# Loading the chunks of x in pairs, and the first weight block in six pieces, in an eight-core encoder layer

## The edit

Each half of x now has its own place of four chunks that lie side by side (`stg_own`, `stg_oth`). The first four own chunks load one by one as before; from then on one request brings two chunks, 8 KB of each partition in place of 4 KB, and is requested when both chunks that lay there have been read by ScalarE and VectorE. Both chunks of a pair are announced by one semaphore (`d_pair`), so the first can be read when the second has landed too. The requests for the other half stand behind the odd chunks in SyncE's program. The first weight block comes in pieces of 1, 1, 2, 4, 4 and 4 chunks in place of 1, 1, 2, 2, 2, 2, 2, 2 and 2; the first three are requested at once, the others when 2, 5 and 9 chunks have their gain.

```diff
-WK_AT = [0, 1, 2, 4, 6, 8, 10, 12, 14, 16]
+WK_AT = [0, 1, 2, 4, 8, 12, 16]
+
+WK_BEHIND = [0, 0, 0, 2, 5, 9]
 WV_AT = [0, 2, 4, 8, 12, 16]
...
-        stg = [at(R_F + 16384 + i * 4 * NOWN, 4 * NOWN) for i in range(3)] + [at(o + 16384, 4 * NOWN)]
+        stg_own = at(R_F + 32768 - 16 * NOWN, 16 * NOWN)
+        stg_oth = at(R_F + 16384, 16384)
+        xsq3 = at(o + 16384, 2180, BF16)
         o += 16384 + 4 * NOWN
-        xsq = [at(o + i * 2180, 2180, BF16) for i in range(3)] + [at(R_F + 16384 + 12 * NOWN, 2180, BF16)]
+        xsq = [at(o + i * 2180, 2180, BF16) for i in range(3)] + [xsq3]
...
-        d_wk = [sem(f"d_wk{i}") for i in range(9)]
+        d_pair = [sem(f"d_pair{i}") for i in range(2)]
+        d_wk = [sem(f"d_wk{i}") for i in range(6)]
...
+        def x_chunk(n):
+
+            i = n % 4
+            return stg_own[:, i * NOWN:(i + 1) * NOWN] if n < 16 else stg_oth[:, i * 1024:(i + 1) * 1024]
+
+        def x_landed(n):
+
+            return (d_stg[n], 16) if n < 4 else (d_pair[n // 2 % 2], 16 * (n // 4))
...
             def square_own(k):
-                e.wait_ge(d_stg[k % 4], 16 * (k // 4 + 1))
+                e.wait_ge(*x_landed(k))
...
-                e.activation(xsq[k % 4][:, 0:NOWN], stg[k % 4], AF.Square).then_inc(s_sq, 1)
+                e.activation(xsq[k % 4][:, 0:NOWN], x_chunk(k), AF.Square).then_inc(s_sq, 1)
 
             def square_oth(k):
-                e.wait_ge(d_stg[k % 4], 16 * (k // 4 + 5))
+                e.wait_ge(*x_landed(16 + k))
                 e.wait_ge(s_xst, 16 + k - 3)
-                e.activation(xsq[k % 4][:, 0:1024], stg[k % 4][:, 0:1024], AF.Square).then_inc(s_sq, 1)
+                e.activation(xsq[k % 4][:, 0:1024], x_chunk(16 + k), AF.Square).then_inc(s_sq, 1)
...
-            for i in range(9):
-                if i >= 4:
-                    e.wait_ge(s_xcv, WK_AT[i] - 4)
+            for i in range(6):
+                if WK_BEHIND[i]:
+                    e.wait_ge(s_xcv, WK_BEHIND[i])
                 piece(3, 0, WK_AT[i], WK_AT[i + 1], d_wk[i])
...
-            for k in range(4, 16):
-                e.wait_ge(s_sq, k - 3)
-                e.wait_ge(s_xcv, k - 3)
-                e.dma_start(out=stg[k % 4], in_=xo_d[:, k * NOWN:(k + 1) * NOWN]).then_inc(d_stg[k % 4], 16)
+            for m in range(2, 8):
+                e.wait_ge(s_sq, 2 * m - 2)
+                e.wait_ge(s_xcv, 2 * m - 2)
+                i = m % 2
+                e.dma_start(out=stg_own[:, 2 * i * NOWN:(2 * i + 2) * NOWN],
+                            in_=xo_d[:, 2 * m * NOWN:(2 * m + 2) * NOWN]).then_inc(d_pair[i], 16)
...
-            def other(k):
-                e.wait_ge(s_sq, 13 + k)
-                e.wait_ge(s_xcv, 13 + k)
-                e.dma_start(out=stg[k % 4][:, 0:1024], in_=xr_d[:, k * 1024:(k + 1) * 1024]).then_inc(d_stg[k % 4], 16)
+            def other(m):
+
+                n = max(2 * m + 14, 16)
+                e.wait_ge(s_sq, n)
+                e.wait_ge(s_xcv, n)
+                i = m % 2
+                e.dma_start(out=stg_oth[:, i * 2048:(i + 1) * 2048],
+                            in_=xr_d[:, m * 2048:(m + 1) * 2048]).then_inc(d_pair[i], 16)
...
                 if what == ("post", 7):
-                    for k in range(4):
-                        other(k)
+                    for m in range(2):
+                        other(m)
...
                 for k in OTH_AFTER.get(what, ()):
-                    if k + 4 < 16:
-                        other(k + 4)
+                    if k % 2 and k + 4 < 16:
+                        other((k + 3) // 2)
```

More of the change, by code:

```diff
@@ L1154, in _ @@
             for k in (1, 3):
-                e.dma_start(out=stg[k], in_=xo_d[:, k * NOWN:(k + 1) * NOWN]).then_inc(d_stg[k], 16)
+                e.dma_start(out=x_chunk(k), in_=xo_d[:, k * NOWN:(k + 1) * NOWN]).then_inc(d_stg[k], 16)
             def square_own(k):
-                e.wait_ge(d_stg[k % 4], 16 * (k // 4 + 1))
+                e.wait_ge(*x_landed(k))
                 if k < 4:
@@ L1432, in gain @@
             def gain(own, k):
-                e.wait_ge(d_stg[k % 4], 16 * (k // 4 + (1 if own else 5)))
+                n = k if own else 16 + k
+                e.wait_ge(*x_landed(n))
                 if own:
-                    e.tensor_scalar(uO[:, k, :], stg[k % 4], g1T[:, k:k + 1], None, ALU.mult).then_inc(s_xcv, 1)
+                    e.tensor_scalar(uO[:, k, :], x_chunk(n), g1T[:, k:k + 1], None, ALU.mult).then_inc(s_xcv, 1)
                 else:
-                    e.tensor_scalar(uR[:, k, :], stg[k % 4][:, 0:1024], g1T[:, k:k + 1], None,
+                    e.tensor_scalar(uR[:, k, :], x_chunk(n), g1T[:, k:k + 1], None,
                                     ALU.mult).then_inc(s_xcv, 1)
```

## What the kernel has to compute

```python
def rmsnorm(x, g):
    xf = x.astype(jnp.float32)
    xf = xf * lax.rsqrt(jnp.mean(xf * xf, axis=-1, keepdims=True) + EPS)
    return xf.astype(x.dtype) * g
...
        u = rmsnorm(h, norm1_g[l])
        proj = jnp.einsum('bsd,de->bse', u, w_in[l])               # (B, S, IN_WIDTH)
        # q, k with their own norms and axial rotary; v; f for the Fourier group
...
        a_out = rmsnorm(attention_group(q, k, v), attn_out_g[l])
        f_out = rmsnorm(fourier_group(f, w_fmix[l]), fourier_out_g[l])
        mix = jnp.concatenate([a_out, f_out], axis=-1)            # (B, S, MIX_WIDTH)
        h = h + jnp.einsum('bse,ed->bsd', mix, w_out[l])
        # then a gated MLP with a depthwise conv, and a final norm
```

## Where the time went without the edit

| | before |
|---|---|
| median of 3 runs | 1448.29 us (1447.51 to 1450.64) |
| profiled execution, its own time | 1447.69 us |
| its span on the slowest core | 1446.2 us (cores 1439.9 to 1446.2) |
| TensorE matmul busy | 1386.8 us (96%) |
| VectorE busy | 1007.6 us (70%) |
| ScalarE busy | 531.0 us (37%) |
| DMA engines, first four fortieths of the span, busy tenths | 8, 9, 8, 6 |
| TensorE, first four fortieths, busy tenths | 4, 7, 9, 9 |

### Profiler output for the unedited kernel

The page is one execution under the profiler, slowest core; times in us unless marked ns, Lnnn a source line. Parts: engine busy times, 40 slices in busy tenths (PEclk is TensorE's granted clock), DMA queues, the critical chain, the costliest instruction groups (busy, mean ns, idle before and its releaser), DMA issues.

```text
span 1446.2 us, 29175 instructions; the slowest of 8 cores (1439.9 to 1446.2 us)
## 1 busy us (share of the span) xinstructions
PE 1386.8 (96%) x10883; PEld 950.7 (66%) x10883; DVE 1007.6 (70%) x1655; ACT 531.0 (37%) x977; POOL 99.9 (7%) x149
## 2 busy tenths in 40 slices
PE   4799999999999999999999999999999999999996
PEld 2344444577669667877777777777777777777745
DVE  2258377644655558688988877777787777777777
ACT  3357451489882322232232222222222222222244
POOL 1212120000000000000000000000000000000000
PEclk9999999999999999999999999999999999999999
DMA  8986314202308601444444443344444334453436
GB/s 212 184 188 204 76 34 97 53 8 62 87 4 209 112 1 30 74 83 86 74 81 88 88 85 72 75 79 88 89 88 87 73 72 77 88 102 67 76 76 222
DMA packets 45485, 132.00 MB, mean 91 GB/s; under 512 B 4641, under 2 KB 13858, under 8 KB 45218
## 3 DMA queue, kind: packets, MB, share of 16 engines
q0 software_dynamic: 25200, 90.45, 34.9%
q1 hardware_dynamic: 19858, 38.63, 8.5%
q10 hardware_dynamic: 288, 1.05, 0.2%
HBM read 212.16 MB, written 8.39 MB: 153 GB/s over the span
## 4 chain that ended last, share of the span: by engine, by line
PE 82%; DVE 7%; DMA 6%; issue 3%; ACT 2%; POOL 0%; DVEq 0%; SPq 0%; ACTq 0%; POOLq 0%
PE psum L1025 33%; PE psum L1041 17%; PE psum L641 8%; PE psum L971 5%; PE psum L728 4%; PE psum L708 3%; PE psum L1017 3%; DMA arena<-xT_own 3%; PE psum L1092 3%; PE psum L897 2%; DMA arena<-rope 1%; DMA arena<-win 1%; PE psum L766 1%; DVE arena L1696 1%; PE psum L600 1%
## 5 line engine op out<-in xcount | busy, mean ns | idle before, releaser
L1025 PE MATMUL psum<-arena 128*128 128x258 bf16 x4480 | 526.6, 273 | 6.2 <-DVE arena L1825 5.5
L1025 PEld LDWEIGHTS psum<-arena 128*128 128x128 bf16 x4480 | 435.6, 97 | 105.6 <-issue 10.4
L1041 PE MATMUL psum<-arena 128*128 128x512 bf16 x1152 | 274.5, 379 | 0.0
L1346 ACT ACTIVATE arena<-arena 128x512 f32<-128x512 f32 x120 | 98.0, 817 | 424.6 <-DVE arena L1833 205.4
L641 PE MATMUL psum<-arena 128*128 128x512 bf16 (+1 forms) x864 | 192.5, 379 | 0.5 <-DMA arena<-win 0.5
L1041 PEld LDWEIGHTS psum<-arena 128*128 128x128 bf16 x1152 | 112.2, 97 | 103.0
L641 PEld LDWEIGHTS psum<-arena 128*128 128x128 bf16 (+1 forms) x864 | 81.8, 97 | 94.0 <-issue 0.9
L1278 ACT ACTIVATE arena<-psum 128x1024 bf16<-128x1024 f32 x128 | 129.4, 1024 | 20.8 <-PE psum L708 14.8
L1782 DVE TENSOR_TENSOR arena<-psum,arena 128x512 f32<-128x512 f32 x160 | 109.7, 686 | 18.9 <-PE psum L1041 18.9
L1765 DVE SCALAR_TENSOR_TENSOR arena<-arena 128x512 f32<-128x512 f32 x120 | 89.5, 746 | 36.8 <-ACT arena L1346 36.8
L1351 ACT ACTIVATE arena<-arena 128x512 f32<-128x512 f32 x88 | 54.9, 624 | 121.1 <-DVE arena L1768 121.1
(11 more groups left out here) (167 smaller groups left out, 1440.8 us busy)
## 6 DMA issues: line engine op xcount, KB each, us to landing
arena<-wup POOLq DMA_DIRECT2D x44, 1024.0 KB, 8.6
arena<-wdn POOLq DMA_DIRECT2D x32, 512.0 KB, 9.8
arena<-xT_nat SPq DMA_DIRECT2D x16, 513.0 KB, 9.7
arena<-win POOLq DMA_DIRECT2D x4, 2048.0 KB, 21.8
arena<-xT_oth SPq DMA_DIRECT2D x16, 512.0 KB, 5.0
arena<-wout POOLq DMA_DIRECT2D x4, 2048.0 KB, 21.6
arena<-xT_own SPq DMA_DIRECT2D x14, 513.0 KB, 9.6
arena<-rope SPq DMA_DIRECT2D x34, 128.0 KB, 4.3
```

The lines of the kernel that those rows point to most:

```text
L1025: m = e.matmul(group(g)[:, h, :], weights[:, k, :], tokens[:, k, 256 * h:256 * h + 258], start=first and k == 0, stop=last and k == 7, ski ...
L1041: m = e.matmul(ps(6 + n % 2), w[:, j, c0:c0 + 128], actT[:, act_slot(cbase + j), t0:t0 + 512], start=j == 0, stop=j == nch - 1)
L1346: e.activation(quad_dst(quad), quad_src(c, quad)[:, :, 1:257], AF.Identity, bias=cb[:, ch:ch + 1], scale=cw[:, 3 * ch + 1:3 * ch + 2]).the ...
```

## On the chip

New time over old: 1.0092, so slower.

The changed kernel took 1462.49 us (median of 4 runs, 1460.01 to 1463.69) where the kernel before took 1448.64 us (1447.51 to 1450.64): a ratio of 1.0092, 95% interval 1.0074 to 1.0109, so 13.9 us slower by the medians. 1447.5 us had been forecast, at most 1451.5. Executions that were disturbed as a whole (1500 us and above, in the kernel before too) are left out of every ratio here.

A forecast was written before the change was run, and what follows sets the result against it. Loading was taken to bound the kernel until about 57 us, then a chain to a weight load TensorE awaits. First stage -1.5 us, second +1.3 us, sum -0.2 us; leaning towards the packets gave 1447.5 us, range 1443.5 to 1451.5 us.

The forecast's parts named there:

- The later pairs of the second stage cost ScalarE its lead, mostly not VectorE's time: 0.3 us.: Other half of x: later pairs, requested only when both earlier chunks are consumed, eat ScalarE's lead; counted as +0.3 us.
- second stage: Loading and processing the other half of x: predicted +1.3 us, from a later first load and later pair requests.
- The weight load that held the chain of the kernel before for 17.68 us: Other half of x: TensorE waits for this load, reached from the first chunk through ScalarE, VectorE and the rope load.
- The first load of the second stage lands about 1 us later.: Start of the other half: the first load becomes a pair, 1.7 us more transfer, counted as 1 us given VectorE's slack.
- The strongest way to the other side: two or three waits of 1.7 us, 1452 us.: Other half: ScalarE loses its lead at every pair, VectorE and TensorE wait; 1452 us; slower by over 0.2%: chance 0.24.
- Half as many packets save 1 us.: Own half's loading: pairs remove 768 packets on the hardware queue; 1 us saved, assumed between bounds of 0 and 6.5 us.
- With the other pair under way the engines stay fed, and at the end two chunks are left in place of three: -1.5 us for the first stage.: Own half: one fewer final matmul group saves 1.5 us, fewer packets 1 us, late pair landing gives back 1 us.
- first stage: Loading the own half of x under the weights, until about 57 us: predicted -1.5 us.

## Review

### Why the prediction was wrong

**The main cause.** The loss lies in the other half of x, between about 100 and 165 us. A pair of chunks is requested when both chunks in its place have been read, so its first chunk is requested later than before (on the slowest cores chunk 4 at 114.8 us in place of 107.9, chunk 12 at 142.3 in place of 133.8), and it can be used only when the second has landed too. The squares of each chunk then come late, and their sum stands in TensorE's program between two projection tiles, so TensorE stops. With only the other half in pairs the kernel lost 0.74% (0.56 to 0.92); with only the other half put back to single chunks the changed kernel took 1449.76 us beside 1447.22 us of the one before, 0.2% by the medians. With the pairs, TensorE on the slowest core waited 1.97, 2.07, 2.11 and 5.72 us for squares, and behind two of these waits the granted clock fell to the lower level and a tile took 5.3 us in place of 3.6.

**What made it so large.** The longest wait is a collision. GpSimd requests a 2 MB weight block behind its rotary tables and a certain tile, at 139 to 140 us on the slowest cores, and in the kernel before the last chunks of x had been requested by then (133.8 to 139.1 us), on every core by a margin of 0.1 to 1.5 us. The late pairs were requested at 142.3 and 145.9 us instead, shared the DMA engines with the weights and took 15.1 us (median) to land; with the last four chunks requested singly they took 5.7 us, no core waited half a us or more there, and the loss was 0.55% in place of 0.92%. How far behind the weights the pairs went out decided how dear it was: in the profiled executions of the changed kernel and of the one with only the other half in pairs, both last pairs went out behind the weights on 14 cores; on nine the first of them was 1.3 us behind, they took 7.8 to 10.0 us (median of the two) and TensorE waited 3.4 us at most; on five it was 1.9 to 3.4 us behind, they took 12.0 to 15.8 us and TensorE waited 2.8 to 7.2 us. The late request by itself, with a transfer and a semaphore for every chunk, cost 0.33% (0.16 to 0.50), and on the slowest core of the execution that was profiled its chunks took a median of 16.8 us to land beside the weights. The other part of the other half's 0.74% is the difference, about 0.41%, and came with the pair as one transfer. The Trainium skill (DMA: Bandwidth & Descriptors, section on queues, rings and completion order) states that a DMA engine takes turns between the queues that have work for it; the 15.1 us against 5.7 us agree with that.

Point by point:

- **"The later pairs of the second stage cost ScalarE its lead, mostly not VectorE's time: 0.3 us."** This is the step that failed. It looked at VectorE, and the one who waited was TensorE, behind ScalarE. In the kernel before, TensorE on the slowest core already waited 0.91 us for a square at 111.6 us (on five of the eight cores 0.4 to 2.0 us): there was no lead to use up there. The stage cost about 10.7 us (0.74% of 1447 us), not the 1.3 us that were counted for it.
- **The weight load that held the chain of the kernel before for 17.68 us.** The prediction read it as something that comes later by as much as VectorE does. It did not ask what the last requests of x would meet when they come later themselves. That is the missing term, 5.4 us by the runs (changed kernel less the one with the last four chunks single, loosely known).
- **"The first load of the second stage lands about 1 us later."** Right: it held the chain 6.37 us in place of 5.42, and TensorE's first wait for squares grew by as much, from 0.91 to 1.97 us.
- **"The strongest way to the other side: two or three waits of 1.7 us, 1452 us."** The mechanism is the one that came, and it was left outside the range of 1443.5 to 1451.5 us. It was sized without the collision and without the clock that TensorE lost after two of the waits (1.7 and 1.8 us).
- **"Half as many packets save 1 us."** Not borne out. The queue's share of the engines' time in the first 60 us fell from 44.6 to 42.1% on the slowest cores (1.5 us over 16 engines), but with only the own half in pairs, and as many packets gone, it was 44.0% as a mean of eight cores, beside 43.6% in a kernel that kept them all. The Trainium skill (DMA: Bandwidth & Descriptors, section Bandwidth) advises to batch DMAs to 1 MiB and more, from loads issued by GpSimd; with loads of 1 MB in place of 0.5 MB on SyncE's queue the kernel here became slower, and no run shows that the engines' time fell by them.
- **"With the other pair under way the engines stay fed, and at the end two chunks are left in place of three: -1.5 us for the first stage."** Wrong in sign. With only the own half in pairs the kernel lost 0.21% (0.10 to 0.32), 3 us: the tile behind the first block began 2 to 3 us later as a mean of eight cores (56.0 us, beside 53.0 to 54.0 us in the three kernels that load the own half chunk by chunk). And the engines were not fed. In the changed kernel, and in the three others with six weight pieces, the pairs bunch together. VectorE's rows for the own half in the kernel after (start us, us, in brackets the idle time before):

```profile
25.74 1.42 DVE L1451 TENSOR_SCALAR arena<-arena 128x1026 bf16<-128x1026 f32 x2 [9.08 <-DMA arena<-xT_own]
28.00 1.42 DVE L1451 TENSOR_SCALAR arena<-arena 128x1026 bf16<-128x1026 f32 x2 [0.83 <-DMA arena<-xT_own]
37.38 1.42 DVE L1451 TENSOR_SCALAR arena<-arena 128x1026 bf16<-128x1026 f32 x2 [7.96 <-DMA arena<-xT_own]
39.83 1.42 DVE L1451 TENSOR_SCALAR arena<-arena 128x1026 bf16<-128x1026 f32 x2 [1.03 <-DMA arena<-xT_own]
49.01 1.42 DVE L1451 TENSOR_SCALAR arena<-arena 128x1026 bf16<-128x1026 f32 x2 [7.76 <-DMA arena<-xT_own]
51.55 1.42 DVE L1451 TENSOR_SCALAR arena<-arena 128x1026 bf16<-128x1026 f32 x2 [1.13 <-DMA arena<-xT_own]
```

Two pairs land within 2.5 us, all four places are read and requested again at nearly one time, and then nothing comes for 8 to 9 us. The busy tenths of the DMA engines from 24 to 56 us, in 40 slices, of the kernel after and of the kernel before:

```profile
DMA  9861009599999899960395999989999999998797
```
```profile
DMA  9999999989999899999999999799999631055999
```

After, the engines stand still or nearly so at 26.4 to 28.8 us and at 38.4 to 40 us, while each bunch is being read; before, only at the end, when x was in. And since the last two pairs landed 2.5 us apart, TensorE had four groups left behind them (50.02 to 56.93 us), not two. The bunching does not explain the whole cost, though: with the own half in pairs and the weights in nine pieces the pairs were read 4.2 to 6.5 us apart on the slowest core, and the first block ended as late. What makes the own half late there is not shown.

Two parts were measured by themselves, the own half in pairs (0.21%) and the other half in pairs (0.74%), and together they make 0.95%, beside 0.92% measured for the whole; each is known to 0.1 to 0.2% either way. The split of the other half into late requests (0.33%) and landing as a whole is less sure: with the own half still in pairs, two transfers in place of the one for each pair took 0.26% off, not 0.41%.

**What stays open.** Whether the pair's one transfer costs by its one semaphore or by its longer rows; no run parts the two. How much of the pairs' cost on a core is set by its neighbour. In the one profiled execution of the changed kernel the cores with even numbers began the tile behind the first block at 58.1 to 59.4 us and those with odd numbers at 52.6 to 53.8 us; in the kernel before, the two cores of a couple (0 and 1, 2 and 3, and so on) lay 0.5 to 6.2 us apart. The Trainium skill (HBM Reference, its opening) says that two cores share a memory stack; no run here shows that this is why. Also open is why the late request alone cost about 2 to 4 us in five executions and 9.6 us in two; in the traced one of 9.6 us the weight load got 2.3 us ahead of the chunks on the slowest core, and none of the five was traced.

### What to carry to other kernels

When transfers are merged into the same buffers, each is requested when the last part of its place is free and is usable when its last part has landed; with two places in all, ask for every consumer whether the lead was there to give, above all for a short instruction that stands in a full engine's program. Then list what else the DMA engines are asked for around the new, later times of request: a load that used to go out just ahead of a 2 MB one (here by 0.1 to 1.5 us) now goes out behind it. Before counting on fewer packets, compare the queue's row on several cores and runs: between cores of one execution it differed here by 2.7 to 9.7 points of the engines' time, more than the 2.5 points that looked like a saving.

### What the runs showed of the hardware

- Beside a 2 MB load from GpSimd's queue, requests of 1 MB on SyncE's queue took longer the further behind it they went out: a median of 7.8 to 10.0 us to land on nine cores where the first was 1.3 us behind, 12.0 to 15.8 us on five where it was 1.9 to 3.4 us behind. Four requests of 0.5 MB that went out together, 2.3 us behind it, took 16.8 us; four of 0.5 MB, three of them ahead of it, took 5.7 us.
- Rows of 8 KB in place of 4 KB halved the packets of twelve chunks (864 fewer), and a saving of the DMA engines' time by that is not shown: 44.0% of it with the fewer packets, 43.6% with all, as means of eight cores.
- The length of a wait did not by itself decide the clock that followed. On the slowest core of the changed kernel a wait of 2.07 us was followed by a tile at the full clock (granted 1.00, 3.61 us) and waits of 2.11 and 5.72 us by tiles at the lower level (granted 0.53 and 0.50, 5.27 and 5.38 us); on core 3 of the same execution a wait of 1.59 us was followed by the lower level (granted 0.54, 5.30 us), on core 7 one of 2.10 us by the full clock (granted 1.00, 3.61 us).
